# Latent attention: pairwise column maxima, a stride-zero stationary column, and shift, exponential and values per head

**Profile.** The page is one execution under the profiler, slowest core; times in us unless marked ns, Lnnn a source line. Parts: engine busy times, 40 slices in busy tenths (PEclk is TensorE's granted clock), DMA queues, the critical chain, the costliest instruction groups (busy, mean ns, idle before and its releaser), DMA issues.

```text
span 521.4 us, 6909 instructions; the slowest of 8 cores (490.8 to 521.4 us)
## 1 busy us (share of the span) xinstructions
PE 461.2 (88%) x2766; PEld 415.7 (80%) x2766; DVE 226.4 (43%) x331; ACT 136.3 (26%) x236; POOL 139.4 (27%) x238
## 2 busy tenths in 40 slices
PE   0724899999899979999979999789999999999993
PEld 0224577888788879888757898779999999999992
DVE  0878896865562452573487957531000000000001
ACT  2302577210000021433775750121000000011001
POOL 0161200085645530103112200020454543350000
PEclk9955899999889998999989999987888888888887
DMA  8999445575664369744000000099998666663002
GB/s 235 336 342 311 131 141 152 177 229 181 192 196 127 107 205 319 207 134 162 1 2 0 1 1 1 0 299 334 343 349 295 228 211 193 198 186 113 0 1 46
DMA packets 27598, 87.16 MB, mean 167 GB/s; under 512 B 3120, under 2 KB 5040, under 8 KB 27568
## 3 DMA queue, kind: packets, MB, share of 16 engines
q1 hardware_dynamic: 27568, 86.74, 52.5%
HBM read 85.35 MB, written 1.38 MB: 166 GB/s over the span
## 4 chain that ended last, share of the span: by engine, by line
PE 61%; DVE 17%; DMA 12%; ACT 5%; issue 2%; SPq 1%; DVEq 0%; ACTq 0%
PE psum L1831 21%; PE psum L1529 13%; PE psum L1537 8%; DMA ada_raw<-in_ada 7%; PE psum L1611 5%; DVE ada_sums L1200 5%; DMA ada_first<-in_ada 4%; DVE ention_queries_and_gates L1440 3%; PE psum L1809 3%; PE psum L1791 2%; PE psum L1576 2%; DVE weights_a L1176 2%; PE psum L1750 1%; DMA raw_weights_b<-in_w 1%; PE psum L1762 1%
## 5 line engine op out<-in xcount | busy, mean ns | idle before, releaser
L1831 PE MATMUL psum<-h,raw_weights_c 128*128 128x147 f32 (+1 forms) x512 | 79.6, 329 | 1.8 <-ACT h L1143 1.8
L1831 PEld LDWEIGHTS psum<-h,raw_weights_c 128*128 128x128 f32 x512 | 79.2, 225 | 2.0 <-issue 2.0
L1611 PE MATMUL psum<-weights_a,h_hi 128*128 128x288 f32 (+1 forms) x256 | 68.1, 355 | 0.0
L1200 DVE SCALAR_TENSOR_TENSOR ada_sums<-ada_raw,silu_c,ada_sums 128x512 f32<-128x512 f32 x60 | 46.6, 821 | 32.4 <-DMA ada_raw<-in_ada 32.3
L1503 DVE TENSOR_TENSOR u<-psum,conv_sums 128x441 f32<-128x441 f32 (+1 forms) x8 | 4.6, 580 | 106.2 <-ACT conv_sums L1156 106.2
L1611 PEld LDWEIGHTS psum<-weights_a,h_hi 128*128 128x128 f32 x256 | 45.3, 193 | 5.5 <-issue 0.5
L1537 PE MATMUL psum<-h_hi,weights_a 128*128 128x512 f32 x128 | 44.1, 416 | 2.9 <-DVE h_lo L703 2.3
L1611 PE MATMUL psum<-weights_a,h_lo 128*128 128x288 f32 (+1 forms) x128 | 44.8, 350 | 0.0
L1529 PE MATMUL psum<-u,raw_weights_c 128*128 128x147 f32 x268 | 39.3, 317 | 0.0
L1529 PEld LDWEIGHTS psum<-u,raw_weights_c 128*128 128x128 f32 x268 | 39.1, 215 | 0.0
L1537 PEld LDWEIGHTS psum<-h_hi,weights_a 128*128 128x128 f32 x128 | 25.0, 195 | 12.4 <-DVE h_lo L703 2.8
(11 more groups left out here) (228 smaller groups left out, 824.5 us busy)
## 6 DMA issues: line engine op xcount, KB each, us to landing
raw_weights_c<-in_w SPq DMA_DIRECT2D x47, 512.0 KB, 7.8
ada_raw<-in_ada SPq DMA_DIRECT2D x34, 512.0 KB, 4.3
raw_weights_a<-in_w SPq DMA_DIRECT2D x26, 512.0 KB, 9.1
raw_weights_b<-in_w SPq DMA_DIRECT2D x17, 512.0 KB, 7.8
ada_first<-in_ada SPq DMA_DIRECT2D x14, 512.0 KB, 18.1
x_slots<-in_x SPq DMA_DIRECT2D x2, 2048.0 KB, 16.6
raw_weights_a<-in_w SPq DMA_DIRECT2D x5, 384.0 KB, 3.6
raw_weights_c<-in_w SPq DMA_DIRECT2D x5, 384.0 KB, 3.9
```

The lines of the kernel that those rows point to most:

```text
L1200: ins = dve.scalar_tensor_tensor(out=total, in0=w, scalar=silu_c[:, k:k + 1], in1=total, op0=ALU.mult, op1=ALU.add)
L1611: ins = pe.matmul(dst, x[:, k, cols], weights(part, k), start=(k == 0 and j == 0), stop=(k == KT - 1 and j == 2))
L1831: ins = pe.matmul(out[:, Q * j + at:Q * j + Q], w[:, P * k:P * k + P], hn[:, k, at:], start=(k == 0), stop=(k == KT - 1))
```

**Old kernel.**

| what | value |
|---|---|
| median of 3 runs | 506.41 us (505.77 to 513.77) |
| profiled execution, slowest core: span | 521.4 us |
| spans of the cores in it | 490.8 to 521.4 us |
| PE busy | 461.2 us (88%) |
| PEld busy | 415.7 us (80%) |
| DVE busy | 226.4 us (43%) |
| ACT busy | 136.3 us (26%) |

**Reference program.**

```python
def mla_fn(qa, qp):
    qn, qr = qa
    s = (jnp.einsum("bqhd,bkhd->bhqk", qn, k_nope) + jnp.einsum("bqhd,bkd->bhqk", qr, kr_all)).astype(jnp.float32) * mla_scale
    mask = (k_pos[None, :] // CHUNK) <= (qp[:, None] // CHUNK)
    s = jnp.where(mask, s, -1e30)
    w = jax.nn.softmax(s, axis=-1).astype(v_mla.dtype)
    return jnp.einsum("bhqk,bkhd->bqhd", w, v_mla)
```

**Patch.** The maximum over the eight key tiles is taken by element-wise maxima instead of one strided reduction: three `pair` steps per group, each over two tiles at a time against two (the first: tiles 0, 1 against 2, 3), and a closing one in `col_max`. No diagonal matrices are written: the broadcast matmul takes the row maximum's column, read with stride zero, as the stationary operand and the identity as the moving one. The subtraction, the exponential and the wait of the value products go head by head. Scratch tiles are laid out anew.

```diff
--- before.py
+++ after.py
@@ -117,11 +117,11 @@
 """
 ATTENTION_STAGES = """
     score00 mask7 score01 terms7 mask6 score02 sz7 terms6 score03 sz6 terms5 carry5 score06 score04 sz5 terms4
-    score07 carry4 sc7 score05 sz4 score10 col_max0 weights7 score11 score12 terms3 sc6 row_max0 score13
-    weights6 sz3 score14 sc5 carry3 shift0 weights5 carry2 score15 sc4 probs0 sc3 score16 weights3 score17
-    terms2 col_max1 weights4 terms1 sz2 carry1 sz1 weighed0 score20 terms0 row_max1 carry0 score21 score22 sz0
+    score07 carry4 sc7 pair00 score05 sz4 score10 pair03 pair02 col_max0 weights7 score11 score12 terms3 sc6 row_max0 score13
+    weights6 sz3 score14 sc5 carry3 shift0 weights5 carry2 score15 sc4 probs0 sc3 pair10 score16 weights3 score17
+    terms2 pair13 pair12 col_max1 weights4 terms1 sz2 carry1 sz1 weighed0 score20 terms0 row_max1 carry0 score21 score22 sz0
     sc2 sc1 weights2 score23 weights1 sc0 shift1 weights0 score24 score25 probs1 stick_out score26 score27
-    col_max2 row_max2 shift2 probs2 weighed1 weighed2
+    pair20 pair22 pair23 col_max2 row_max2 shift2 probs2 weighed1 weighed2
 """
 WE_STEPS = [s.split(":") for s in ATTENTION_PRODUCTS.split() if s[:2] == "we"]
 WO_EARLY = len(WE_STEPS)
@@ -489,13 +489,13 @@
         ada_scope = ExitStack()
         ada_raw = sbuf(ada_scope)("ada_raw", [2, 1024])
         ada_scope.close()
-        zqs = keep("q_latents", [3, Q])
-        zsq = keep("q_latents_squared", [3, Q])
+        zq_pair = keep("q_latents_and_squares", [2, 3, Q])
+        zqs, zsq = zq_pair[:, 0], zq_pair[:, 1]
         sqT = keep("stick_queries", [2, Q])
         rqg = keep("retention_queries_and_gates", [4, Q])
         rqs, rgs = rqg[:, 0:2], rqg[:, 2:4]
-        eg = keep("retention_gate_sigmoid", [2, Q])
-        rstd_q = keep("q_rstd", [Q])
+        gate_and_rstd = keep("gate_sigmoid_and_q_rstd", [3, Q])
+        eg, rstd_q = gate_and_rstd[:, 0:2], gate_and_rstd[:, 2]
         state = keep("retention_state", [2, P])
         state_new = keep("retention_state_new", [2, P])
         lat_scope = ExitStack()
@@ -565,7 +565,7 @@
         probs = s2("mla_probs", [2, NT, 3, Q])
         second.close()
 
-        diag, recip, col_max = zqs, zsq, rqg[:, 0:3]
+        recip, col_max, pair_max = gate_and_rstd, rqg[:, 0:3], zq_pair
 
         third = ExitStack()
         s4 = sbuf(third)
@@ -660,7 +660,7 @@
         s_carry = sem("stick_carry_written")
         s_w = sem("stick_weights_written")
         s_cmax = sem("key_lane_max_written")
-        s_diag = sem("max_diagonals_written")
+        s_shift = sem("shifted_scores_written")
         s_p = sem("probs_written")
         s_xn = sem("second_normed_written")
         s_h2n = sem("h2_even_written")
@@ -714,6 +714,7 @@
                 ins.then_inc(self.s, 1)
                 self.eng.wait_ge(self.s, self.n)
 
+        heads_before = [sum(len(hs) for hs in MLA_GROUPS[:g]) for g in range(3)]
         own = slice(CTX, S)
         h_count = KT
         block = ctx.enter_context(nc.Block())
@@ -1130,9 +1131,13 @@
                                    ACT.Identity, bias=v("mla_ctx", t)).then_inc(s_readA, 1)
                 elif what == "probs":
                     hs = len(MLA_GROUPS[i])
-                    wait_read(act, f"MB{i}", "D")
-                    p = probs[:, i % 2, :, 0:hs]
-                    act.activation(p, p, ACT.Exp, scale=MLA_SCALE).then_inc(s_p, 1)
+                    for j in range(hs):
+                        if j < hs - 1:
+                            act.wait_ge(s_shift, heads_before[i] - i + j + 1)
+                        else:
+                            wait_read(act, f"MB{i}", "D")
+                        p = probs[:, i % 2, :, j]
+                        act.activation(p, p, ACT.Exp, scale=MLA_SCALE).then_inc(s_p, 1)
                 elif what == "wo":
                     wait_read(act, f"wo{i}", "D")
                     act.activation(sq_c[:, i], res[:, i], ACT.Square).then_inc(s_sqres, 1)
@@ -1430,6 +1435,19 @@
                     mask = table("mla_own").rearrange("p (t q) -> p t q", t=2)[:, t - T_OWN]
                     dve.tensor_tensor(probs[:, g % 2, t, 0:hs], bank(n)[:, 0:hs * Q].rearrange("p (h q) -> p h q", h=hs),
                                       mask.unsqueeze(1).broadcast_to([P, hs, Q]), ALU.add).then_inc(s_readD, 1)
+                elif what == "pair":
+
+                    (g, t), hs = i, len(MLA_GROUPS[i[0]])
+                    a, b = 2 * t, 2 * t + 2
+                    if t:
+                        for n in range(a, b):
+                            wait_read(dve, f"SC{g}{n}", "A" if n < T_OWN else "D")
+                        before = pair_max[:, :, 0:hs]
+                    else:
+                        a, b = 2, 4
+                        wait_read(dve, f"SC{g}3", "A")
+                        before = probs[:, g % 2, 0:2, 0:hs]
+                    ch.link(dve.tensor_tensor(pair_max[:, :, 0:hs], before, probs[:, g % 2, a:b, 0:hs], ALU.max))
                 elif what == "col_max":
 
                     hs = len(MLA_GROUPS[i])
@@ -1437,9 +1455,8 @@
                     wait_read(dve, f"SC{i}{NT - 1}", "D")
                     if i:
                         wait_filled(dve, f"MTb{i - 1}")
-                    dve.tensor_reduce(col_max[:, 0:hs].rearrange("p h q -> p (h q)"),
-                                      probs[:, i % 2, :, 0:hs].rearrange("p t h q -> p (h q) t"), AX, ALU.max)\
-                        .then_inc(s_cmax, 1)
+                    out = col_max[:, 0:hs]
+                    dve.tensor_tensor(out, pair_max[:, 0, 0:hs], pair_max[:, 1, 0:hs], ALU.max).then_inc(s_cmax, 1)
                 elif what == "row_max":
 
                     hs = len(MLA_GROUPS[i])
@@ -1451,18 +1468,13 @@
                         dve.tensor_reduce(row_max[:rows, part, 0:hs],
                                           bank(n)[:rows, 0:hs * P].rearrange("p (h k) -> p h k", h=hs), AX, ALU.max)\
                             .then_inc(s_readD, 1)
-                    wait_read(dve, f"MTb{i}", "D")
-                    for j in range(hs):
-                        dve.tensor_scalar(diag[:, j, 0:P], ident, row_max[:, 0, j:j + 1], None, ALU.mult)
-                        last = dve.tensor_scalar(diag[:Q - P, j, P:Q], ident[:Q - P, 0:Q - P],
-                                                 row_max[:Q - P, 1, j:j + 1], None, ALU.mult)
-                    last.then_inc(s_diag, 1)
                 elif what == "shift":
                     hs, n = len(MLA_GROUPS[i]), f"MB{i}"
                     wait_filled(dve, n)
-                    p = probs[:, i % 2, :, 0:hs].rearrange("p t h q -> p t (h q)")
-                    dve.tensor_tensor(p, p, bank(n)[:, 0:hs * Q].unsqueeze(1).broadcast_to([P, NT, hs * Q]),
-                                      ALU.subtract).then_inc(s_readD, 1)
+                    for j in range(hs):
+                        p = probs[:, i % 2, :, j]
+                        dve.tensor_tensor(p, p, bank(n)[:, Q * j:Q * j + Q].unsqueeze(1).broadcast_to([P, NT, Q]),
+                                          ALU.subtract).then_inc(s_shift if j < hs - 1 else s_readD, 1)
                 elif what == "weighed":
 
                     hs, n = MLA_GROUPS[i], f"PV{i}"
@@ -1771,21 +1783,23 @@
                     ins.then_inc(s_full, 1)
                 elif name[:2] == "MB":
                     g = int(name[2])
-                    pe.wait_ge(s_diag, g + 1)
+                    wait_read(pe, f"MTb{g}", "D")
                     wait_bank_free(pe, name)
                     for j in range(len(MLA_GROUPS[g])):
-                        pe.matmul(out[:, Q * j:Q * j + P], ones, diag[:, j, 0:P], start=True, stop=True)
-                        ins = pe.matmul(out[:, Q * j + P:Q * j + Q], ones[:Q - P], diag[:Q - P, j, P:Q],
-                                        start=True, stop=True)
+                        pe.matmul(out[:, Q * j:Q * j + P], row_max[:, 0, j:j + 1].broadcast_to([P, P]), ident,
+                                  start=True, stop=True)
+                        ins = pe.matmul(out[:, Q * j + P:Q * j + Q],
+                                        row_max[:Q - P, 1, j:j + 1].broadcast_to([Q - P, P]),
+                                        ident[:Q - P, 0:Q - P], start=True, stop=True)
                     ins.then_inc(s_full, 1)
                 elif name[:2] == "PV":
                     g = int(name[2])
-                    pe.wait_ge(s_p, g + 1)
                     pe.wait_ge(s_ones, 1)
                     wait_read(pe, "UV6", "A")
                     wait_read(pe, "UV7", "D")
                     wait_bank_free(pe, name)
                     for j, h in enumerate(MLA_GROUPS[g]):
+                        pe.wait_ge(s_p, heads_before[g] + j + 1)
                         for t in range(NT):
                             w = v_ext[:, t, h // 2].rearrange("p a e -> p (a e)")[:, HV * (h % 2):HV * (h % 2) + P]
```

**Effect.** Faster: a run takes 1.6% less time than it did.

| what | before | after |
|---|---|---|
| median of 4 runs | 506.09 us | 496.60 us |
| ratio of the times | | 0.9844, 95% interval 0.9808 to 0.9880 |
| first logit matmul to first output-projection matmul behind the last reciprocals, core 5 | 88.94 us | 81.44 us |
| the same on the other cores | 88.7 to 90.2 us | 81.4 to 81.6 us |
| PE idle in it for the column maxima | 5.0 us | 0 |

The account below looks back on a forecast made before the run. The prediction took TensorE to bound the kernel from the attention on. Ended waits summed to 4 to 5.5 us gained; allowing for ScalarE it took 4.5, giving 501.9 us, range 498.5 to 506.5.

Parts of the forecast that it names:

- The change is worth the TensorE waits it ends, and no more.: From the attention on: only ended TensorE waits count, out of about 9.5 us; 4 to 5.5 us gained.
- The pauses behind the maximum: Before the transposes: TensorE's 5.0 us wait shrinks to nearly nothing, as the maximum comes 5 us earlier.
- The 0.8 us before a logit matmul: TensorE's waits before logit matmuls: 0.8 us, of which half may go.
- ScalarE, 18 of 20 us busy: From 250 to 270 us: part of the gain can return as waits for ScalarE's copies; 4.5 us taken.
- The 3.0 us behind the last reciprocals: Before the first output-projection matmuls: TensorE's 3.0 us wait stays, as the change does not touch that tail.
- The feed-forward weights: Behind the attention: weights stream at 0.97 of the DMA engines, start with the attention's end and move with it.
- The strongest way to a slower kernel: In VectorE's order: maxima awaiting logit copies delay mask additions and carries, 1 to 2 us net per group; near 508 us.
- VectorE's work: Over the three head groups: some 12 us vanish; maxima 3.5 us per group instead of 6.6, diagonals' 1.6 gone.

Follow-up runs that it names:

- the first filling of the pause: The kernel before the change with 22 extra unread matmuls ahead of the wait for the first column maximum; one timed run gave 508.99 us.

**Why the prediction was wrong.**

The prediction was 501.9 us with a range down to 498.5; measured were 496.6. The direction was right, the size was not: it expected 4.5 us and 7.9 of 506 came (ratio 0.9844), 7.5 of them seen in the trace between the first logit matmul and the first output-projection matmul behind the last reciprocals (88.94 to 81.44 us on one core). Taken from the 506.4 us that the prediction started from, these 7.5 us alone would give 498.9 us, just inside the range. The 2.3 us from there to 496.6 are not traced to the change; single executions of the kernel before took 501.2 to 506.4 us, so they can be chance. The rest of the miss is not: the gain was forecast 3.0 us smaller than the stretch shows it.

The main cause of the measured outcome is the pairwise maximum. It brings the column maximum of the first head group 3.7 us earlier, and with it alone, diagonals and undivided steps put back, the stretch took 81.8 us and the kernel 0.985 of the time before (interval 0.977 to 0.992). With everything of the change except the pairwise maxima it took 88.9 us and the time was the same (1.0007). The 7.5 us divide so, by the marks of one core:

- 5.0 us: TensorE's pauses before the three sets of transposes (3.62, 0.36 and 1.02).
- 1.7 us: the matmuls between the first transposes and the broadcast, 5.17 us before and 3.48 after. Behind the pause of 3.62 us the granted clock was 0.59 over 4 us and is 1.00 now.
- 0.8 us: what is left of 7.5. Of it 0.7 lies between the second and the third transposes, about half of that at a logit matmul that waited for VectorE's division, which stands behind the second long reduction in VectorE's order; the list of waits showed 0.2 us of it. What the rest is made of stays open.

Point by point:

- "The change is worth the TensorE waits it ends, and no more." This is the step that failed, and with it the sum, which held 5.0 us of pauses, up to 0.4 of a logit wait and a deduction for ScalarE, but nothing for what follows a pause. A wait of TensorE here cost its length and then, for the longest, a stretch at a lower clock whose matmuls the profile counts as busy. When 14 unused matmuls filled that pause in the kernel before, the maximum came just as late, the clock stayed at 1.00 and the broadcast came 1.65 us earlier, 1.4 us of which were left at the end of the stretch. One core of eight paid more before the change: 90.2 us for the stretch where the others took 88.7 to 89.0, with a granted clock of 0.50 over 4 us behind its pause; with the strided reduction put back into the new kernel one core also took 90.2 us. The Trainium skill's page "TensorE: Matmul & The Clock Gate", in the section "HAM oscillation — how this bites in real kernels", describes this pattern: idle gaps put the array back to its slow state, and the work behind each gap starts slow. The traces here agree, with 0.59 and 0.50 behind pauses of 3.6 us.
- The pauses behind the maximum were to fall from 5.0 us to nearly nothing: right, they are gone. The reason given was off. The prediction let only one pair and the closing maximum, 1.6 us, follow the last logit. The kernel has two pairs and the closing maximum there, 2.9 us (265.61 to 268.48), at the point where the reduction of 6.6 us used to start, 16 us into the stretch. The maximum so came 3.7 us earlier, not 5, which was only just enough: the transposes start 0.05 us behind it.
- The 0.8 us before a logit matmul were to go half: they stand at 0.8 us. As this wait (for the mask addition) lies before the first maximum, nothing of the change reaches it.
- ScalarE, 18 of 20 us busy, was to give part of the gain back: it did not; no new wait of TensorE for it appears.
- The 3.0 us behind the last reciprocals were to stay: they do, 3.0 us.
- The feed-forward weights were to move along with the end of the attention: they did. The 60 us behind it show 57.63 us of PE busy before and after, and 327 and 330 GB/s of traffic.
- The strongest way to a slower kernel, maxima that hold up mask additions and carries in VectorE's queue: not seen, as no wait of TensorE was added. With the first two groups' maxima moved directly before the closing one, the stretch grew only by the 1.0 us by which the first maximum came later.
- VectorE's work was to shrink by some 12 us; it shrank by 8 to 10, compared core by core. In three groups the maxima take 11.0 us instead of 17.7, where 3.5 us for a group of three heads was forecast and 4.0 came; the diagonals' 4.3 us went as forecast. Against that, one step of the stick-breaking part, right behind the reduction of the second group's transposes, took 1.79 us on every core instead of 0.78. With the pairwise maxima alone it took 0.78, so it comes with the other edits; why, no run shows. The work that left VectorE with those other edits is not worth anything by itself: the kernel without diagonals and with steps per head, but with the strided reduction, was no faster.

**What to carry to other kernels.**

Price a pause of TensorE with the microseconds behind it: compare the same matmuls behind and ahead of the pause, and read the granted clock in windows of a few microseconds, since the wait list holds only the idle part. Work taken off a second engine counts only where it moves the instruction that ends a wait; here the column-maximum reduction held nearly all of it, and dropping the 4.3 us of diagonals brought nothing as long as that reduction stayed. The pause of 3.0 us that is left before the output projection would be the next to end: it cost its length, and on half the cores about 1.1 us more (an estimate from 2.35 against 1.29 us for the first eight matmul records behind it). For a change of a few microseconds in a program whose cores start a stage up to 9 us apart, compare the length of the stage and not the span.

**What the runs showed of the hardware.**

- A maximum over eight tiles by one reduction with its innermost step across tiles takes (6.638 - 4.442) / (3,576 - 2,384) = 1.84 ns for each element read. Element-wise f32 operations over whole rows take (3.880 - 2.637) / 1,192 = 1.04 ns. A reduction along a contiguous row of PSUM took 0.55 us for 384 elements and 0.43 for 256, or 0.9 ns for each further one. So the step between elements looks like the cost, not the reduction; no run here tried a contiguous reduction out of SBUF. The Trainium skill's page "VectorE: DVE Perf Modes", in "Rules for kernel authors", advises to consider restructuring a `tensor_reduce` on the hot path; the kernel with the pairwise maxima alone agrees, with 7.2 us.
- A stationary operand read with stride zero from one column costs TensorE nothing that shows: the broadcast's first pair of matmuls has 0.38 us in either form.
- A matmul of 149 f32 columns is two instructions in the records and takes 0.25 us from start to start at full clock (22 of them 5.6 us). Counting records as matmuls made the first filling of the pause too long.
- Pauses of 0.36, 1.01 and 1.02 us left the granted clock at 1.00; those of 3.6 us were followed by slower matmuls on all eight cores. The pause of 3.0 us before the output projection went either way: the first eight matmul records behind it took 2.35 us on five cores before the change and 2.2 to 2.4 on four after it, and 1.3 to 1.4 us on the others (granted clock over 4 us 0.61 on core 5 and 1.00 on core 4 before). How low and how long it went differed between cores with the same pause of 3.6 us (4.96 to 5.17 us on seven cores and 6.47 us on one from transposes to broadcast).
